# Prompt attention: sub-head scores taken from the unpadded queries on the upper and lower 64 array rows, with doubled score banks in early blocks and another VectorE order in late ones

## The chip, the cores and the metric

The kernel runs on one core of a Trainium2 chip. The metric is the device time of one execution in microseconds (us). Engines are named as in the profile: PE is TensorE, PEld its weight loads, DVE is VectorE, ACT is ScalarE, POOL is GpSimd, SP is the engine that issues most DMAs. PSUM has eight banks of 512 fp32 columns, and PE writes its products there.

## The reference

One layer of a hybrid decoder runs for a prompt of 1024 tokens and for eight sequences of four new tokens: a normalised and modulated input, one projection, differential attention beside a gated short convolution, an output projection, and a mixture of 32 experts. The change lies in the attention of the prompt:

```python
N_HEADS = 4; N_SUB = 2 * N_HEADS; HEAD_DIM = 64; Q_BLOCK = 128        # SEQ = 1024
def _diff_weights(s, lam):
    p = jax.nn.softmax(s, axis=-1)
    p = p.reshape(b, N_HEADS, 2, q, k)
    return p[:, :, 0] - lam * p[:, :, 1]

def block(args):                                   # one block of 128 queries, 8 blocks
    q_blk, i = args
    s = jnp.einsum('bqhd,bkhd->bhqk', q_blk, k) * scale
    s = jnp.where(k_pos[None, :] <= q_pos[:, None], s, -jnp.inf)
    a = _diff_weights(s, lam)
    return jnp.einsum('bhqk,bkhe->bqhe', a.astype(v.dtype), v)
```

Each head has two sub-heads with a head dimension of 64. Their two softmaxes are subtracted, and the difference is applied to the values.

## The kernel before

The program is written engine by engine: each engine has a fixed list of instructions, and semaphores order the lists. No scheduler moves anything; an engine runs its list strictly as written.

Prompt attention runs over `w` from 0 to 31, where block `i = w // 4` holds 128 queries and `h = w % 4` is a head. Block `i` looks at `128 * (i + 1)` keys, so blocks 0 to 3 have up to 512 keys (one PSUM bank per sub-head) and blocks 4 to 7 more (two banks). In the text, early means blocks 0 to 3 and late means blocks 4 to 7. For each `w`:

- PE, `scores(w, u)` (L629): one product per sub-head `u` and per 512 keys. The stationary operand is a padded query tile `qz` of 128 rows, in which the 64 rows of the other sub-head are zero, so that the product runs over all 128 rows of `kT`. POOL fills these tiles (`pad_queries`, L1589 and L1590). Scores of sub-head 0 lie in banks 0 and 1, those of sub-head 1 in banks 2 and 3.
- DVE, `maxima(w, u)`: adds the causal mask to the last 128 columns (L1235) and takes the negative row maximum (L1238).
- ACT, `exps(w, u)` (L922): the exponential into `pexp`, with its row sum.
- DVE: two reciprocals (L1257, L1258), the ratio (L1259), and the weight difference `adiff` (L1264).
- PE: transposes of `adiff` (L672); ACT: the copy to `adT` (L946); PE: `weighted_values` (L638).

PE's list for one `w` is: `scores(w+1, 0)`, `scores(w+1, 1)`, `weighted_values(w-1)`, and the transposes of `w`, which wait for `adiff` of `w`. Scores of a sub-head wait until the exponential of the same sub-head of the head before has read the bank. DVE's list for one `w` is: `maxima(w+1, 0)`; then, once both exponentials of `w` are done, reciprocals, ratio and `adiff` of `w`; then `maxima(w+1, 1)`. ACT's list is `exps(w+1, 0)`, the copy of `adT` of `w`, `exps(w+1, 1)`. Where `h == 2`, DVE also writes the normalised attention rows of the block before (`attention_rows`, L1244 and L1246), for which POOL supplies a root and ACT four sums of squares (L931); at `w == 12` DVE also builds the sample group's query tile (L1274, L1279).

Each fp32 product appears in the trace as two pairs of a weight load and a matmul pass; a transpose is one pass. The stage after prompt attention, the sample group's attention, waits on PE and on DVE for the last transposed attention rows (L644) of block 7.

Of the kernel before, what the change touches and what calls it, by code (L numbers as in the profile page):

```python
# [15 lines left out]
ALU = mybir.AluOpType  # L16
ACT = mybir.ActivationFunctionType
AX_X = mybir.AxisListType.X

P = 128  # L20
# [5 lines left out]
NT = SEQ // P + 1  # L26
TOK = SEQ + NSAMP
AW = 512
HEADS, SUBS, HD = 4, 8, 64
# [65 lines left out]
def build(nc, consts, x_prompt, x_sample, cache_k, cache_v, state_conv, page_table, c_prompt, c_sample,  # L95
# [23 lines left out]
    with ExitStack() as ctx:  # L119
        K = 1024  # L120
# [64 lines left out]
        adT = at("adT", O_H + 20 * K, [P, SEQ // P, P])  # L185
        qz = [at(f"qz{i}", O_AB + 4 * K * i, [P, 2, HEADS, P]) for i in range(2)]
        ajunk = at("ajunk", O_H + 32 * K, [P, P])
# [98 lines left out]
        cv_ps gates_sb cu_done conv_done nc_ps nc_sb nc_out ncT_done  # L286
        qz_done s_ps mask_done nmax_done exp_done adiff_done adT_ps adT_sb o_ps ssqh_done rstdh_done att_done attT_ps attT_sb
        dscore_ps page_in kseq_in0 kseq_in1 kseq_in2 vseq_in0 vseq_in1 kp_ps kp_sb qbd_done ds_ps dnew_done dmax_done dexp_done pair_done
# [216 lines left out]


        def bank(b, n=512, rows_=P):
            return psum[0:rows_, b, 0:n]
# [13 lines left out]
        def _(pe):  # L522
# [93 lines left out]

            def scores(w, u):

                i, h = divmod(w, HEADS)
                if w == 0 and u == 0:  # L620
                    pe.wait_ge(W["qz_done"], 1)
                elif h == 0 and u == 0:
                    pe.wait_ge(W["qz_done"], i + 1)
                if w >= 1:
                    pe.wait_ge(W["exp_done"], 2 * w + u - 1)
                nk = P * (i + 1)
                for a in range(0, nk, 512):
                    b = min(nk, a + 512)
                    last = mm(psum[:, 2 * u + a // 512, 0:b - a], qz[i % 2][:, u, h, :], kT[:, h, a:b], start=True, stop=True)  # L629
                last.then_inc(S["s_ps"], 1)  # L630

# [19 lines left out]
            pe.wait_ge(W["kT_sb"], NT)  # L651
            scores(0, 0)
            scores(0, 1)
            for w in range(8 * HEADS):
                i, h = divmod(w, HEADS)
                if w + 1 < 8 * HEADS:
                    scores(w + 1, 0)
                    scores(w + 1, 1)
                if w >= 1:
# [178 lines left out]
        def _(act):  # L838
# [76 lines left out]
            def exps(w, u):  # L915
                nk = P * (w // HEADS + 1)
                act.wait_ge(W["nmax_done"], 2 * w + u + 1)
                if w >= 2:
                    act.wait_ge(W["adiff_done"], w - 1)
                src = psum[:, 2 * u:2 * u + 2, :].rearrange("p b n -> p (b n)")[:, 0:nk]  # L920
                k = 2 * (w % 2) + u
                A(pe2[w % 2][:, u, 0:nk], src, ACT.Exp, bias=nm[:, k:k + 1], accum_out=ls[:, k:k + 1]).then_inc(S["exp_done"], 1)  # L922
# [180 lines left out]
        def _(dve):  # L1103
# [127 lines left out]
            def maxima(w, u):  # L1231
                i = w // HEADS
                dve.wait_ge(W["s_ps"], 2 * w + u + 1)
                diag = scores[:, u, P * i:P * i + P]
# [3 lines left out]
                RED(nm[:, k:k + 1], scores[:, u, 0:P * (i + 1)], AX_X, ALU.max, negate=True).then_inc(S["nmax_done"], 1)  # L1238

# [11 lines left out]
            for w in range(8 * HEADS):  # L1251
                i, h = divmod(w, HEADS)
                if w + 1 < 8 * HEADS:
                    maxima(w + 1, 0)
                dve.wait_ge(W["exp_done"], 2 * w + 2)
                l0, l1 = ls[:, 2 * (w % 2):2 * (w % 2) + 1], ls[:, 2 * (w % 2) + 1:2 * (w % 2) + 2]
# [286 lines left out]
        def _(pool):  # L1543
# [39 lines left out]


            def pad_queries(i):

                if i >= 2:
                    pool.wait_ge(W["s_ps"], 8 * (i - 1))
                link(nc.gpsimd.tensor_copy(qz[i % 2][0:64, 0, :, :], qT[0:64, :, P * i:P * i + P]))  # L1589
                nc.gpsimd.tensor_copy(qz[i % 2][64:P, 1, :, :], qT[64:P, :, P * i:P * i + P]).then_inc(S["qz_done"], 1)  # L1590
                pool.wait_ge(W["qz_done"], i + 1)

            pool.wait_ge(W["qT_sb"], NT)
            for i in range(2):
                link(nc.gpsimd.memset(qz[i][64:P, 0, :, :], 0.0))
                link(nc.gpsimd.memset(qz[i][0:64, 1, :, :], 0.0))
                pad_queries(i)

            pool.wait_ge(W["nc_sb"], 1)
            pool.dma_start(cp_out, nc_row[0:2, :]).then_inc(S["nc_out"], 16)  # L1600
            pool.dma_start(cs_out, nc_row[2:18, :]).then_inc(S["nc_out"], 16)
            for i in range(8):
                if i + 2 < 8:
                    if i >= 1:
                        pool.wait_ge(W["rstdh_done"], i)
                    pad_queries(i + 2)
                pool.wait_ge(W["ssqh_done"], 4 * i + 4)
                inverse_root(hrs, hss, P, SUBLN_EPS, S["rstdh_done"])
# [85 lines left out]
```

## Time and profile before

| | |
|---|---|
| median of 3 runs | 1547.0 us (1543.46 to 1553.66) |
| span of the profiled execution | 1539.1 us |
| PE busy | 1306.9 us (85%) |
| DVE busy | 744.7 us (48%) |
| ACT busy | 568.3 us (37%) |
| score products (L629), PE busy | 77.7 us, 192 passes |

The span is counted from the first to the last instruction of one execution that was taken by the profiler; for that execution no time of its own is given beside its span, and the median of the runs is 7.9 us above it. Busy shares are averages over stages with different limits. Prompt attention lies between about 484 and 648 us. In this stage PE is busy for 130.9 us of 164.5, DVE for 120.5 and ACT for 88.1, so none of the three is busy all the time. A matmul's end in the profile is modelled, and the passes of one group overlap by about 0.2 us at their ends, so the starts of successive groups tell more than the durations.

### The profile page before, as it was taken

Reading aid. Unit: us, or ns where it says so; the run is one execution under the profiler, and the core shown is the slowest. Engines: PE = TensorE matmul, PEld = TensorE weight load, DVE = VectorE, ACT = ScalarE, POOL = GpSimd, SP = SyncE. Lnnn points to the kernel's source line nnn. Section 1 sums busy time; section 2 is a strip of 40 time slices with the busy share of each in tenths; the row PEclk is TensorE's granted clock in tenths of the full one; section 3 lists DMA queues with packets and bytes.
Section 4 is the critical chain, followed back from the end, with each engine's and each line's share of the span. In section 5 each row is a group of like instructions: output and inputs, shape, how many; then the busy total and the mean of one; then the engine's idle time right before and its main releaser. Section 6 shows DMA issues by size and latency. Waiting matters only on the chain.

```text
span 1539.1 us, 20098 instructions
## 1 busy us (share of the span) xinstructions
PE 1306.9 (85%) x5769; PEld 883.9 (57%) x5770; DVE 744.7 (48%) x1101; ACT 568.3 (37%) x786; POOL 283.7 (18%) x289
## 2 busy tenths in 40 slices
PE   4879999999997799789999899638989989899920
PEld 1334444366665466566565688426767777677720
DVE  4863232201113887511011454567865556888747
ACT  4530111000001556422232122206755546777633
POOL 0020000010000111000000011112554344554424
PEclk9989999999998999999999899758999999999965
DMA  8981200011100200077664311406875765888545
GB/s 288 367 318 32 82 28 26 16 46 42 41 0 0 84 1 1 1 233 237 193 173 126 127 41 42 183 16 247 303 269 200 272 251 218 313 303 324 216 157 184
DMA packets 84544, 230.86 MB, mean 150 GB/s; under 512 B 16101, under 2 KB 28517, under 8 KB 72165
## 3 DMA queue, kind: packets, MB, share of 16 engines
q1 hardware_dynamic: 70288, 203.80, 37.6%
q0 software_dynamic: 14192, 26.24, 4.8%
q8 instruction: 36, 0.59, 0.2%
q14 instruction: 28, 0.23, 0.1%
HBM read 220.42 MB, written 34.21 MB: 165 GB/s over the span
## 4 chain that ended last, share of the span: by engine, by line
PE 64%; DVE 10%; DMA 9%; issue 7%; ACT 5%; POOL 2%; DVEq 2%; ACTq 1%; SPq 1%; POOLq 0%
PE psum L530 19%; PE psum L583 12%; PE psum L611 11%; PE psum L690 4%; DMA xg<-h_scratch,gidx 4%; PE psum L517 4%; PE psum L705 2%; PE psum L629 2%; DMA wada<-in_w_ada_dram 2%; PE psum L638 2%; DVE xgL L1493 1%; ACT pexp L922 1%; DVEq L332 1%; PE psum L672 1%; DMA wgu<-in_w_up_dram 1%
## 5 line engine op out<-in xcount | busy, mean ns | idle before, releaser
L583 PE MATMUL psum<-wqkv,hT 128*128 128x512 f32 (+1 forms) x432 | 187.5, 594 | 0.0
L611 PE MATMUL psum<-hT,wcv 128*128 128x352 f32 x576 | 170.9, 459 | 0.0
L1485 DVE TENSOR_TENSOR wguL<-wgu,wguH 128x2048 fp32r<-128x2048 f32 x64 | 146.7, 2294 | 39.9 <-ACT wguH L1034 39.2
L530 PE MATMUL psum<-wguH,xgH 128*128 128x512 f32 x320 | 130.8, 409 | 33.0 <-DVE xgL L1493 33.0
L611 PEld LDWEIGHTS psum<-hT,wcv 128*128 128x128 f32 x576 | 109.3, 190 | 60.6
L583 PEld LDWEIGHTS psum<-wqkv,hT 128*128 128x128 f32 (+1 forms) x432 | 77.8, 182 | 103.2 <-issue 103.1
L1034 ACT CAST wguH<-wgu 128x2048 fp32r<-128x2048 f32 x64 | 120.3, 1912 | 23.5 <-issue 14.2
L530 PE MATMUL psum<-wguH,xgL 128*128 128x512 f32 x320 | 126.7, 396 | 0.0
L530 PE MATMUL psum<-wguL,xgH 128*128 128x512 f32 x320 | 126.4, 395 | 0.0
L1553 POOL TENSOR_SCALAR small<-small 128x1 f32<-128x1 f32 (+3 forms) x36 | 20.1, 559 | 508.4 <-ACT ajunk L1011 213.5
L629 PE MATMUL psum<-kT,qz 128*128 128x512 f32 (+3 forms) x192 | 77.7, 520 | 19.5 <-ACT pexp L922 18.2
L530 PEld LDWEIGHTS psum<-wguH,xgH 128*128 128x128 f32 x320 | 61.2, 191 | 50.3 <-issue 38.8
L1489 DVE TENSOR_TENSOR wdnL<-wdn,wdnH 128x2048 fp32r<-128x2048 f32 x32 | 73.2, 2287 | 15.2 <-ACT wdnH L1038 14.9
L1634 POOL DMA_INDIRECT xg<-h_scratch,gidx x40 | 70.5, 1763 | 34.7 <-POOL gidx L1631 34.7
L966 ACT COPY kTp<-psum 128x512 f32<-128x512 f32 x64 | 36.7, 585 | 106.7 <-PE psum L705 106.7
L1289 DVE TENSOR_TENSOR snew<-psum,cst 32x4 f32<-32x4 f32 x8 | 1.2, 150 | 150.6 <-PE psum L713 150.6
L1640 POOL COPY sidx<-yidx 128x1 int32 (+1 forms) x40 | 42.0, 1050 | 167.8 <-ACT yrow L1059 167.5
L690 PE MATMUL psum<-vseq,aTs 128*128 128x512 f32 x128 | 68.2, 694 | 4.1 <-DVE aTs L1305 4.1
L530 PE MATMUL psum<-wdnH,hidH 128*128 128x512 f32 x160 | 66.3, 414 | 6.1 <-issue 4.1
L1038 ACT CAST wdnH<-wdn 128x2048 fp32r<-128x2048 f32 x32 | 61.1, 1909 | 26.4 <-issue 25.6
L1206 DVE TENSOR_TENSOR cuT<-psum,cg_sb 128x352 f32<-128x352 f32 (+1 forms) x12 | 6.2, 514 | 133.6 <-ACT cg_sb L908 133.6
L517 PE MATMUL psum<-kTp,qbd 128*32 128x128 f32 x512 | 66.9, 277 | 4.4 <-ACT kTp L966 4.4
(269 smaller groups left out, 2412.1 us busy)
## 6 DMA issues: line engine op xcount, KB each, us to landing
wgu<-in_w_gate_dram SPq DMA_DIRECT2D x32, 1024.0 KB, 4.9
wgu<-in_w_up_dram SPq DMA_DIRECT2D x32, 1024.0 KB, 7.5
wdn<-in_w_down_dram SPq DMA_DIRECT2D x32, 1024.0 KB, 7.4
wada<-in_w_ada_dram SPq DMA_DIRECT2D x24, 1024.0 KB, 8.2
kseq<-in_cache_k_dram SPq DMA_DIRECT2D x64, 256.0 KB, 3.0
vseq<-in_cache_v_dram SPq DMA_DIRECT2D x64, 256.0 KB
yg<-y_scratch SPq DMA_DIRECT2D x16, 512.0 KB, 4.9
wqkv<-in_w_in_dram SPq DMA_DIRECT2D x1, 6144.0 KB, 25.3
```

The source lines that it names most:

```text
L517: last = nc.tensor.matmul(psum[0:32, 2 * (s % 2) + p // 4, P * (p % 4):P * (p % 4) + P], qbd[:, s, c, :], kTp[n % 2][:, c, :], start=(c == ...
L530: ins = mm(out, r32(x(c)), r32(w(c)), start=(begin and c == 0 and k == 0), stop=(end and c == chunks - 1 and k == 2))
L583: last = mm(psum[0:n, 2 + j, :], hT[:, c, P * t:P * t + n], wqkv[:, c, AW * j:AW * j + AW], start=(c == 0), stop=(c == DC - 1))
L611: last = mm(psum[:, 3 * (n % 2) + j, 0:TB], wcv[i % 2][:, c, j, :], hT[:, c, TB * tb:TB * tb + TB], start=(c == 0), stop=(c == DC - 1))
L629: last = mm(psum[:, 2 * u + a // 512, 0:b - a], qz[i % 2][:, u, h, :], kT[:, h, a:b], start=True, stop=True)
L690: last = mm(psum[:, 6, :], aTs[s % 2][:, p, :], vseq[s % 2][:, p, :], start=(s == 0 and p == 0), stop=False)
L1034: nc.scalar.copy(r32(wguH[slot][:, g, :, :]), wgu[slot][:, g, :, :]).then_inc(S["wguH_done"], 1)
L1038: nc.scalar.copy(r32(wdnH[slot][:, :, :]), wdn[slot][:, :, :]).then_inc(S["wdnH_done"], 1)
L1485: TT(r32(wguL[slot][:, g, :, :]), wgu[slot][:, g, :, :], wguH[slot][:, g, :, :], ALU.subtract).then_inc(S["wguL_done"], 1)
L1489: TT(r32(wdnL[slot][:, :, :]), wdn[slot][:, :, :], wdnH[slot][:, :, :], ALU.subtract).then_inc(S["wdnL_done"], 1)
L1634: nc.gpsimd.indirect_dma_start(xg[b][:, :], None, h2_dram, bass.IndirectOffsetOnAxis(ap=gidx[b][:, 0:1], axis=0), bounds_check=TOK - 1, oo ...
L1640: nc.gpsimd.tensor_copy(sidx[b][:, :], yidx[:, bass.ds(j, 1)]).then_inc(S["sidx_done"], 1)
```

## The change

The padded query tiles and POOL's work on them are removed. Each score product now takes 64 rows of `qT` and of `kT` directly: sub-head 0 the rows 0 to 63, sub-head 1 the rows 64 to 127. In the program built from it, these products carry a tile size of 64 by 128 with the tile position at row 0 for sub-head 0 and at row 64 for sub-head 1; before, they had a tile size of 128 by 128. Both sub-heads are issued together, in turn for each stretch of 512 keys.

In early blocks the scores of odd `w` go to the second bank of each pair, so that `scores(w)` waits for the exponentials of `w-2` only; DVE takes both maxima of `w+1` ahead of `adiff` of `w`. In late blocks `scores(w)` waits for both exponentials of `w-1`, and DVE takes both maxima of `w+1` behind `adiff` of `w`. The numbers of products, maxima and exponentials and their lengths stay as they were. The core of the diff:

```diff
+        def score_bank(w, u):
+            return 2 * u + (w % 2 if w < 4 * HEADS else 0)
...
-            def scores(w, u):
+            def scores(w):
                 i, h = divmod(w, HEADS)
-                if w == 0 and u == 0:
-                    pe.wait_ge(W["qz_done"], 1)
-                elif h == 0 and u == 0:
-                    pe.wait_ge(W["qz_done"], i + 1)
-                if w >= 1:
-                    pe.wait_ge(W["exp_done"], 2 * w + u - 1)
+                if i >= 4:
+                    pe.wait_ge(W["exp_done"], 2 * w)
+                elif w >= 2:
+                    pe.wait_ge(W["exp_done"], 2 * w - 2)
                 nk = P * (i + 1)
                 for a in range(0, nk, 512):
                     b = min(nk, a + 512)
-                    last = mm(psum[:, 2 * u + a // 512, 0:b - a], qz[i % 2][:, u, h, :], kT[:, h, a:b], start=True, stop=True)
-                last.then_inc(S["s_ps"], 1)
+                    for u in range(2):
+                        half = slice(64 * u, 64 * u + 64)
+                        last = mm(psum[:, score_bank(w, u) + a // 512, 0:b - a], qT[half, h, P * i:P * i + P], kT[half, h, a:b], start=True, stop=True)
+                        if b == nk:
+                            last.then_inc(S["s_ps"], 1)
...
             for w in range(8 * HEADS):
                 i, h = divmod(w, HEADS)
-                if w + 1 < 8 * HEADS:
+                ahead = w + 1 < 4 * HEADS
+                if ahead:
                     maxima(w + 1, 0)
+                    maxima(w + 1, 1)
                 dve.wait_ge(W["exp_done"], 2 * w + 2)
...
                 STT(adiff[:, 0:nk], p2[:, 1, 0:nk], ratio, p2[:, 0, 0:nk], ALU.mult, ALU.add).then_inc(S["adiff_done"], 1)
-                if w + 1 < 8 * HEADS:
+                if not ahead and w + 1 < 8 * HEADS:
+                    maxima(w + 1, 0)
                     maxima(w + 1, 1)
...
-            def pad_queries(i):
-                ...
-                link(nc.gpsimd.tensor_copy(qz[i % 2][0:64, 0, :, :], qT[0:64, :, P * i:P * i + P]))
-                nc.gpsimd.tensor_copy(qz[i % 2][64:P, 1, :, :], qT[64:P, :, P * i:P * i + P]).then_inc(S["qz_done"], 1)
```

`maxima` and `exps` read the bank that `score_bank` gives.

DVE's list in an early block, one iteration of block 2 (384 keys), before. `psum<-psum,cst` is the mask, `small<-psum` the maximum:

```order
L1235 TENSOR_TENSOR psum<-psum,cst 128x128 [waits s_ps]
L1238 TENSOR_REDUCE small<-psum 128x1 [waits mask_done]
L1257 RECIPROCAL small<-small 128x1 [waits exp_done]
L1258 RECIPROCAL small<-small 128x1
L1259 SCALAR_TENSOR_TENSOR small<-small 128x1 [waits dve_step]
L1264 SCALAR_TENSOR_TENSOR adiff<-pexp_111,small 128x384 [waits adT_ps,dve_step]
L1235 TENSOR_TENSOR psum<-psum,cst 128x128 [waits s_ps]
L1238 TENSOR_REDUCE small<-psum 128x1 [waits mask_done]
```

The same iteration in the changed kernel:

```order
L1240 TENSOR_TENSOR psum<-psum,cst 128x128 [waits s_ps]
L1243 TENSOR_REDUCE small<-psum 128x1 [waits mask_done]
L1240 TENSOR_TENSOR psum<-psum,cst 128x128 [waits s_ps]
L1243 TENSOR_REDUCE small<-psum 128x1 [waits mask_done]
L1264 RECIPROCAL small<-small 128x1 [waits exp_done]
L1265 RECIPROCAL small<-small 128x1
L1266 SCALAR_TENSOR_TENSOR small<-small 128x1 [waits dve_step]
L1271 SCALAR_TENSOR_TENSOR adiff<-pexp_111,small 128x384 [waits adT_ps,dve_step]
```

The mask and maximum of sub-head 1 have moved from behind `adiff` to ahead of the reciprocals. In late blocks the same two pairs stand together behind `adiff`.

PE's list in a late block, one iteration of block 5 (768 keys), before:

```order
L629 MATMUL psum<-kT,qz_115 128x512 [waits exp_done]
L629 MATMUL psum<-kT,qz_115 128x256
L629 MATMUL psum<-kT,qz_115 128x512 [waits exp_done]
L629 MATMUL psum<-kT,qz_115 128x256
L638 MATMUL psum<-v_sb,adT 128x128 [waits adT_sb]
L638 MATMUL psum<-v_sb,adT 128x128 x4
L672 MATMUL psum<-cst,adiff 128x128 [waits adiff_done]
L672 MATMUL psum<-cst,adiff 128x128 x5
```

The same iteration in the changed kernel:

```order
L632 MATMUL psum<-kT,qT 128x512 [waits exp_done]
L632 MATMUL psum<-kT,qT 128x512
L632 MATMUL psum<-kT,qT 128x256 x2
L642 MATMUL psum<-v_sb,adT 128x128 [waits adT_sb]
L642 MATMUL psum<-v_sb,adT 128x128 x4
L675 MATMUL psum<-cst,adiff 128x128 [waits adiff_done]
L675 MATMUL psum<-cst,adiff 128x128 x5
```

Two waits for an exponential have become one, for the later of the two, ahead of all four products. In early blocks PE's list also keeps its sequence: the scores of `w+1` stand behind the transposes of `w-1`, and those wait for `adiff` of `w-1`.

## Rows read from the trace of the kernel before

**Rows 1.** window table, two stretches of prompt attention: us, busy us per engine, granted clock (PEclk), DMA
```profile
490.80:500.00 9.20, 7.31 (x26) 5.28 (x26) 5.78 (x27) 4.03 (x20) 0.00 (x0) 0.50 0.01 2
562.00:584.00 22.00, 20.36 (x107) 13.99 (x105) 17.49 (x42) 13.61 (x31) 3.89 (x7) 1.00 0.00 1
```

**Rows 2.** timeline, a plain early iteration, DVE and PE: start us, us, engine, line, operation
```profile
528.62 0.62 DVE L1264 SCALAR_TENSOR_TENSOR adiff<-pexp,small 128x384 f32<-128x384 f32 x1
...
529.29 0.55 PE L672 MATMUL psum<-cst,adiff 128*128 128x128 f32 x3 [1.04 <-DVE adiff L1264]
...
529.68 1.02 PE L629 MATMUL psum<-kT,qz 128*128 128x512 f32 x2
...
530.74 0.30 DVE L1235 TENSOR_TENSOR psum<-psum,cst 128x128 f32<-128x128 f32 x1 [0.57 <-PE psum L629]
...
531.07 0.69 DVE L1238 TENSOR_REDUCE small<-psum 128x1 f32<-128x512 f32 x1
...
531.68 0.15 DVE L1257 RECIPROCAL small<-small 128x1 f32<-128x1 f32 x1
...
532.18 0.75 DVE L1264 SCALAR_TENSOR_TENSOR adiff<-pexp,small 128x512 f32<-128x512 f32 x1
...
532.85 0.29 DVE L1235 TENSOR_TENSOR psum<-psum,cst 128x128 f32<-128x128 f32 x1
```

**Rows 3.** timeline, one late iteration (768 keys): PE, its weight loads (PEld), ACT
```profile
573.85 1.56 PE L629 MATMUL psum<-kT,qz 128*128 128x512 f32 x4 [0.49 <-ACT pexp L922]
574.38 0.19 PEld L629 LDWEIGHTS psum<-kT,qz 128*128 128x128 f32 x1 [0.24 <-issue]
...
575.24 1.50 PE L638 MATMUL psum<-v_sb,adT 128*128 128x128 f32 x12
...
576.58 0.82 PE L672 MATMUL psum<-cst,adiff 128*128 128x128 f32 x6
...
577.43 0.80 ACT L946 COPY adT<-psum 128x768 f32<-128x768 f32 x1 [1.72 <-PE psum L672]
...
578.13 0.91 ACT L922 ACTIVATE pexp<-psum,small 128x768 f32<-128x768 f32 x1
...
579.18 0.30 PEld L629 LDWEIGHTS psum<-kT,qz 128*128 128x128 f32 x2 [0.89 <-ACT pexp L922]
```

**Rows 4.** timeline, DVE, the iteration before rows 2, with the attention rows
```profile
523.55 0.62 DVE L1264 SCALAR_TENSOR_TENSOR adiff<-pexp,small 128x384 f32<-128x384 f32 x1
...
525.95 0.16 DVE L1244 TENSOR_TENSOR small<-small 128x4 f32<-128x4 f32 x1 [0.97 <-POOL small L1555]
```

**Rows 5.** instruction groups kept apart by shape, 484 to 648 us: count, busy us, mean ns
```profile
L1238 DVE TENSOR_REDUCE small<-psum 128x1 f32<-128x768 f32 x8 | 7.7, 957 | 0.3
...
L1238 DVE TENSOR_REDUCE small<-psum 128x1 f32<-128x512 f32 x8 | 5.5, 691 | 0.3
...
L1238 DVE TENSOR_REDUCE small<-psum 128x1 f32<-128x128 f32 x8 | 2.3, 291 | 0.3
```

**Rows 6.** timeline, PE, sample stage: two array shapes in turn
```profile
657.21 1.06 PE L517 MATMUL psum<-kTp,qbd 128*32 128x128 f32 x8
658.21 0.66 PE L705 MATMUL psum<-cst,kseq 128*128 128x128 f32 x4
658.79 1.06 PE L517 MATMUL psum<-kTp,qbd 128*32 128x128 f32 x8
```

**Rows 7.** timeline, DVE, the last three weight differences
```profile
623.65 1.29 DVE L1264 SCALAR_TENSOR_TENSOR adiff<-pexp,small 128x1024 f32<-128x1024 f32 x1
630.50 1.28 DVE L1264 SCALAR_TENSOR_TENSOR adiff<-pexp,small 128x1024 f32<-128x1024 f32 x1
636.32 1.28 DVE L1264 SCALAR_TENSOR_TENSOR adiff<-pexp,small 128x1024 f32<-128x1024 f32 x1
```

**Rows 8.** instructions of one line (L690): ns min/median/max
```profile
L690 PE MATMUL psum<-vseq,aTs x128: 592/592/1223, 681.0 to 853.1; 128*128 128x512 f32 x128
```

**Rows 9.** instructions of one line (L692)
```profile
L692 PE MATMUL psum<-vnew,aTs x16: 587/640/692, 689.7 to 854.2; 4*128 4x512 f32 x16
```

More of the change, by code:

```diff
@@ L185, in build @@
         adT = at("adT", O_H + 20 * K, [P, SEQ // P, P])
-        qz = [at(f"qz{i}", O_AB + 4 * K * i, [P, 2, HEADS, P]) for i in range(2)]
         ajunk = at("ajunk", O_H + 32 * K, [P, P])
@@ L286, in build @@
         cv_ps gates_sb cu_done conv_done nc_ps nc_sb nc_out ncT_done
-        qz_done s_ps mask_done nmax_done exp_done adiff_done adT_ps adT_sb o_ps ssqh_done rstdh_done att_done attT_ps attT_sb
+        s_ps mask_done nmax_done exp_done adiff_done adT_ps adT_sb o_ps ssqh_done rstdh_done att_done attT_ps attT_sb
         dscore_ps page_in kseq_in0 kseq_in1 kseq_in2 vseq_in0 vseq_in1 kp_ps kp_sb qbd_done ds_ps dnew_done dmax_done dexp_done pair_done
@@ L651, in _ @@
             pe.wait_ge(W["kT_sb"], NT)
-            scores(0, 0)
-            scores(0, 1)
+            pe.wait_ge(W["qT_sb"], NT)
+            scores(0)
             for w in range(8 * HEADS):
@@ L656, in _ @@
                 if w + 1 < 8 * HEADS:
-                    scores(w + 1, 0)
-                    scores(w + 1, 1)
+                    scores(w + 1)
                 if w >= 1:
@@ L919, in exps @@
                     act.wait_ge(W["adiff_done"], w - 1)
-                src = psum[:, 2 * u:2 * u + 2, :].rearrange("p b n -> p (b n)")[:, 0:nk]
+                b = score_bank(w, u)
+                src = psum[:, b:2 * u + 2, :].rearrange("p b n -> p (b n)")[:, 0:nk]
                 k = 2 * (w % 2) + u
@@ L1233, in maxima @@
                 dve.wait_ge(W["s_ps"], 2 * w + u + 1)
-                diag = scores[:, u, P * i:P * i + P]
+                lo = 512 * (score_bank(w, u) - 2 * u)
+                diag = scores[:, u, lo + P * i:lo + P * i + P]
                 TT(diag, diag, C("mask"), ALU.add).then_inc(S["mask_done"], 1)
@@ L1237, in maxima @@
                 k = 2 * (w % 2) + u
-                RED(nm[:, k:k + 1], scores[:, u, 0:P * (i + 1)], AX_X, ALU.max, negate=True).then_inc(S["nmax_done"], 1)
+                RED(nm[:, k:k + 1], scores[:, u, lo:lo + P * (i + 1)], AX_X, ALU.max, negate=True).then_inc(S["nmax_done"], 1)
             def attention_rows(i):
@@ L1582, in _ @@
                 pool.dma_start(vo, v_sb[:, t, :] if t < NT - 1 else vs_row[0:n, :]).then_inc(S[f"kv_out{t % 2}"], 16)
-            def pad_queries(i):
-                if i >= 2:
-                    pool.wait_ge(W["s_ps"], 8 * (i - 1))
-                link(nc.gpsimd.tensor_copy(qz[i % 2][0:64, 0, :, :], qT[0:64, :, P * i:P * i + P]))
-                nc.gpsimd.tensor_copy(qz[i % 2][64:P, 1, :, :], qT[64:P, :, P * i:P * i + P]).then_inc(S["qz_done"], 1)
[L1591 to L1597, printed above, removed]
             pool.wait_ge(W["nc_sb"], 1)
@@ L1602, in _ @@
             for i in range(8):
[L1603 to L1606, printed above, removed]
+                if i >= 1:
+                    pool.wait_ge(W["rstdh_done"], i)
                 pool.wait_ge(W["ssqh_done"], 4 * i + 4)
```

## The prediction

> **What bounds the kernel now.** The change touches prompt attention alone, so I read that stage and not the shares of the whole page. First the table of busy time by stretch: in block 5 PE is busy for 20.36 of 22.00 us, DVE for 17.49 and ACT for 13.61, at a granted clock of 1.00 [rows 1]. No engine is always busy, so the length of an iteration is that of a loop that runs through several engines. Then the timeline, to find the loops.
>
> In an early block the loop is DVE and PE in turn [rows 2]. `adiff` starts at 528.62 and takes 0.62; PE starts the transposes at 529.29, having waited for it, and behind them the scores of sub-head 0 at 529.68 (two passes, 1.02); DVE, which had waited 0.57 for them, masks at 530.74, reduces at 531.07, goes on to the reciprocals at 531.68 and to the next `adiff` at 532.18. That is 3.56 us. The maxima of sub-head 1 follow at 532.85, after `adiff`, while PE transposes: they cost nothing there.
>
> In a late block the loop is PE and ACT [rows 3]. The exponential of sub-head 1 frees its bank; PE computes the scores of sub-head 1 from 573.85, the weighted values from 575.24, the transposes from 576.58; ACT copies them at 577.43 and takes the next exponential of sub-head 1 at 578.13; at 579.18 PE starts the next scores. That is 5.33 us. The scores of sub-head 0 are not in this loop: PE computes them while ACT copies.
>
> The next stage needs the last attention rows on PE and DVE, so what this stage gains or loses reaches the end. No DMA is moved, removed or made to wait otherwise. POOL's work on the padded tiles, two copies per block, is off both loops, and I cost its removal at nothing: what covers it is POOL's own waiting; the one time DVE waits for POOL, 0.97 us per block [rows 4], it waits for the root behind ACT's squares, not for the padding.
>
> **Early blocks.** PE's list still has the scores of `w+1` behind the transposes of `w-1`, which wait for `adiff` of `w-1`. The second bank therefore lets nothing start earlier: the wait for the exponential goes, the wait for `adiff` ahead of it on the same engine stays. But DVE now takes both maxima before the next `adiff`, so the second pair moves from beside the transposes into the loop. Its price is mask start to next instruction, 530.74 to 531.68, or 0.94 us at 512 keys [rows 2]. The reduction takes 691 ns at 512 keys and 291 at 128 [rows 5], a step of 0.13 per 128 keys, so the pair costs 0.54, 0.67, 0.81 and 0.94 in blocks 0 to 3. This holds for the plain iterations, counted by the keys of the head ahead: 2 at 128, 3 at 256, 3 at 384, 2 at 512, or 1.1 + 2.0 + 2.4 + 1.9 = 7.4 us. In an iteration with the attention rows the loop is longer anyway, 523.55 to 528.62 or 5.07 us [rows 2, 4], through the squares, POOL's root and the attention rows on DVE; I take the three of these as unchanged, and likewise the two (in blocks 0 and 3) in which DVE works for another stage. The first head of block 4 gives something back: its maxima now stand behind `adiff`, about 1.1 us (0.94 and one step and a half).
>
> **Late blocks.** The scores of sub-head 0 now wait for the later exponential, and so come into the loop. How long the two sub-heads take together, no row shows, since no product there runs on 64 rows. One pass of 512 columns lasts 0.43 (weight load 0.19 and 0.24 until the next) [rows 3]; shorter ones go by their length. Sub-head 1 alone takes four passes, 1.28 us in block 5. The upper bound is that nothing overlaps: 1.28 more there, and 1.07, 1.28, 1.49 and 1.71 in blocks 4 to 7. The lower is that the two halves of the array work fully side by side: 0 more. I take a value between: PE issues passes in the order of its list, and both passes of sub-head 0 come ahead of both of sub-head 1, so the first pass of sub-head 1 can start when the second of sub-head 0 does. Three passes of 512 then follow each other where one sub-head alone has two: 0.43 more in each late iteration. This is my choice, nearer to the lower end because the halves are disjoint rows and the outputs disjoint banks. The Trainium skill (TensorE: Matmul & The Clock Gate, Part 3: Packing small matmuls) says that matmuls on different row groups run at the same time, that they start and end in program order, and gives 3.07 times for four tiles; no run here shows it yet, and by it the added pass would be 0 to 0.43, by the rows of the trace up to 1.71.
>
> PE also has to change its array shape before and after each pair of scores. The sample stage alternates two shapes [rows 6]: twelve passes of 128 columns take 1.58 us from 657.21 to 658.79, while twelve of one shape take 1.34, 575.24 to 576.58 [rows 3]. Two changes cost 0.24, and I take 0.24 per late iteration and 0.12 per plain early one, where only the first lies in the loop. Its bounds are 0 and twice that.
>
> DVE's new order hides in the late loop: `adiff` starts once the exponential is done and ends before the scores; both maxima then run beside the weighted values and transposes. The end is another matter: in the kernel before, the last `adiff` comes 5.82 us after the one before it, against 6.85 [rows 7], since no maxima of a further head stand ahead of it. That saving of 1.0 goes, because now none ever stand ahead.
>
> **The sum.** Early: 7.4 + 10 x 0.12 - 1.1 = 7.5. Late: 16 x (0.43 + 0.24) + 1.0 = 11.7. Together 19 us on the span of 1539.1, which makes 1558. The median of the runs, 1547.0, stands 7.9 above that span, and the forecast for the median is 1566 us.
>
> **Rivals.**
>
> No overlap. The passes of both sub-heads follow one another. For it: every row shows passes one after the other. Late: 16 x (1.39 + 0.24) + 1.0 = 27.1, where 1.39 is the mean of the four blocks; with the early 7.5 it is 34.6, or 1582 us. Chance 0.22.
>
> Full overlap. The two halves run as two independent arrays. Late: 16 x 0.24 + 1.0 = 4.8; with 7.5 it is 12.3, or 1559 us. Against it: the order of the passes. Chance 0.15. The Trainium skill (TensorEngine Tiling (Array Packing), Theoretical Speedup) gives up to two times for a contraction of 64 or less, which would be this rival.
>
> Short passes, not slower. A pass on 64 rows takes half as long as one on 128, so that both sub-heads take less than one did. It decides from the point where the two together need less than sub-head 1 alone, 1.28 in block 5. Then DVE's order ends the late loop: reciprocals to `adiff` 0.5, `adiff` 0.95, two pairs of 0.33 + 0.88 at 768 keys [rows 2, 5], and the last exponential 1.05 [rows 3], with hand-overs about 5.0 against 5.33, so late blocks gain at most 0.3 each, some 3 in all with the changes of shape. Early, two half passes less per plain iteration return 2.6 of 7.5. The sum is about +3, or 1550 us. Against it: four rows with 512 columns take a median of 640 ns, 128 rows 592 [rows 8, 9], so fewer rows did not make a pass shorter. Chance 0.08. It also shows a floor: even scores that took no time would leave the added maxima in one loop and DVE's order in the other, so I see no mechanism that is faster by over 1%, and give it 0.03.
>
> A lower clock. PE now idles longer in each iteration. In block 0 the granted clock was 0.50, PE at its lower level of 1.2 GHz, with PE busy for 7.31 of 9.20 us, while in block 5 it was 1.00, the level of 2.4 GHz [rows 1]. If it stayed low through block 3, the transposes and two passes in the early loop, about 1.2 us, would double in ten iterations: 12 more, 1578 us. Through the whole stage the late loop would add its PE part, some 3.7, sixteen times: near 1640. Against it: PE stays over half busy, without long gaps. Chance 0.08 for both. The Trainium skill (TensorE: Matmul & The Clock Gate, Part 1) says that the clock follows how busy PE has been; the two stretches agree with that.
>
> **How the numbers follow.** The forecast has the remaining chance, 0.44; its own range, with the changes of shape free or at twice their price, is 1561 to 1571. The range 1554 to 1584 takes in full overlap, no overlap and the milder clock case, and leaves out the short passes, the worst clock and the faster case, under 0.2. A measurement of this kernel tells a change from none at about 1%, 15.5 us, which lies at 1562.5. Slower: 0.34 of the forecast, no overlap 0.22 and the clock 0.08, so 0.64. Same: 0.10 of the forecast, full overlap 0.15 and short passes 0.08, so 0.33. Faster: 0.03.
>
> **What would show it.** In the profile after: in an early block `adiff` should follow both maxima, 4.4 to 5.0 us after the one before at 512 keys instead of 3.56, with DVE idle only while PE transposes and computes scores. In block 5 the weighted values should start 1.7 to 2.0 us after the scores (no overlap: 2.6; full overlap: 1.3 to 1.5), and the iteration should last about 6.0. The granted clock from block 1 on should be as before. I am wrong if the second maxima turn out to run beside PE's transposes, which would need scores of `w+1` before `adiff` of `w-1`, or if a pass on 64 rows is much shorter than 0.43.

## The result, and the profile after

| | before | changed kernel |
|---|---|---|
| median, runs side by side (4 and 4) | 1545.2 us | 1568.3 us (1564.7 to 1572.3) |
| ratio, 95% interval | 1 | 1.0146 (1.0091 to 1.0201) |
| span of the profiled execution | 1539.1 us | 1562.8 us |
| first `adiff` to that of head 16 (the early blocks) | 58.0 us | 76.4 us |
| `adiff` of head 16 to the last (the late blocks) | 85.3 us | 91.6 us |
| score products, PE busy, 192 passes | 77.7 us | 49.7 us |

The change makes the kernel 1.5% slower, within 3 us of the forecast of 1566. The two parts are not the forecast's parts, though: it had 7.5 us for the early blocks and 11.7 for the late ones, and the profile shows 18.4 and 6.2. (The rest of the span's 23.7 lies outside: the first `adiff` comes 2.1 us later, and what follows the last one takes 3.0 less.)

**Early blocks.** The table of busy time by stretch of the changed kernel, to be read beside the first of [rows 1] (columns as there):

```profile
510.00:520.00 10.00, 7.37 (x26) 4.11 (x26) 5.34 (x20) 5.22 (x21) 1.23 (x2) 0.50 0.78 236
...
530.00:540.00 10.00, 7.53 (x28) 4.33 (x26) 6.04 (x20) 4.81 (x18) 1.21 (x2) 0.59 0.00 0
...
550.00:560.00 10.00, 8.40 (x29) 4.58 (x28) 5.88 (x20) 5.52 (x17) 0.19 (x1) 0.57 0.01 2
...
570.00:580.00 10.00, 6.19 (x44) 4.53 (x44) 6.97 (x16) 5.22 (x13) 0.00 (x0) 1.00 0.00 0
```

and the same stretches of the kernel before:

```profile
510.00:520.00 10.00, 6.82 (x30) 3.96 (x30) 7.36 (x26) 5.16 (x18) 2.46 (x4) 1.00 0.75 224
...
530.00:540.00 10.00, 7.26 (x32) 3.85 (x30) 8.47 (x26) 4.88 (x13) 0.00 (x0) 1.00 0.01 2
```

The clock column is the news. Before, PE has the upper level of 2.4 GHz in both stretches; now it has the lower, 1.2 GHz, until about 538 us, and both in turn until about 569. The timeline of one plain early iteration, DVE and PE, answers to [rows 2]:

```profile
527.84 0.62 DVE L1271 SCALAR_TENSOR_TENSOR adiff<-pexp,small 128x384 f32<-128x384 f32 x1
...
528.51 0.90 PE L675 MATMUL psum<-cst,adiff 128*128 128x128 f32 x3 [1.66 <-DVE adiff L1271]
...
529.35 1.65 PE L632 MATMUL psum<-kT,qT 64*128 64x384 f32 x4
...
531.03 0.30 DVE L1240 TENSOR_TENSOR psum<-psum,cst 128x128 f32<-128x128 f32 x1 [2.57 <-PE psum L632]
531.36 0.56 DVE L1243 TENSOR_REDUCE small<-psum 128x1 f32<-128x384 f32 x1
531.84 0.29 DVE L1240 TENSOR_TENSOR psum<-psum,cst 128x128 f32<-128x128 f32 x1
...
532.16 0.56 DVE L1243 TENSOR_REDUCE small<-psum 128x1 f32<-128x384 f32 x1
...
532.64 0.15 DVE L1264 RECIPROCAL small<-small 128x1 f32<-128x1 f32 x1
...
533.14 0.62 DVE L1271 SCALAR_TENSOR_TENSOR adiff<-pexp,small 128x384 f32<-128x384 f32 x1
```

This is 5.30 us from `adiff` to `adiff`. Both pairs of maxima stand in the loop, as predicted: 531.03 to 532.64. But DVE now also waits 2.57 us for the scores, where it had waited 0.57. Some 1.5 of this belongs to the new order, which leaves DVE nothing to do there (the same wait is 1.48 at the upper level, in e4). The other 1.1 is the clock: PE's transposes and passes run at the lower level (0.90 for three transposes that took 0.55).

**Late blocks.** The timeline of one iteration of block 5, to be read beside [rows 3]:

```profile
591.09 0.16 DVE L1264 RECIPROCAL small<-small 128x1 f32<-128x1 f32 x1 [1.43 <-ACT pexp L926]
...
591.61 1.02 DVE L1271 SCALAR_TENSOR_TENSOR adiff<-pexp,small 128x768 f32<-128x768 f32 x1
592.70 0.30 DVE L1240 TENSOR_TENSOR psum<-psum,cst 128x128 f32<-128x128 f32 x1
...
594.03 0.90 ACT L926 ACTIVATE pexp<-psum,small 128x768 f32<-128x768 f32 x1 [2.50 <-DVE small L1243]
594.24 0.96 DVE L1243 TENSOR_REDUCE small<-psum 128x1 f32<-128x768 f32 x1
...
594.92 0.79 ACT L950 COPY adT<-psum 128x768 f32<-128x768 f32 x1
595.60 0.91 ACT L926 ACTIVATE pexp<-psum,small 128x768 f32<-128x768 f32 x1
...
596.65 0.30 PEld L632 LDWEIGHTS psum<-kT,qT 64*128 64x128 f32 x4 [2.25 <-ACT pexp L926]
596.65 1.56 PE L632 MATMUL psum<-kT,qT 64*128 64x512 f32 x8 [2.02 <-ACT pexp L926]
...
597.19 0.19 PEld L632 LDWEIGHTS psum<-kT,qT 64*128 64x128 f32 x2 [0.23 <-issue]
...
597.62 0.19 PEld L632 LDWEIGHTS psum<-kT,qT 64*128 64x128 f32 x2 [0.23 <-issue]
598.14 1.42 PEld L642 LDWEIGHTS psum<-v_sb,adT 128*128 128x128 f32 x12 [0.33 <-issue]
```

Eight passes start at 596.65, and the weighted values follow at 598.14, 1.49 us later. Four passes of one sub-head took 1.39 in [rows 3]. Weight loads come in pairs. So the two halves of the array overlap fully, where the forecast had 1.7 to 2.0 us. The iteration takes 5.54 us against 5.33, and PE waits 2.02 us in it. The loop is no longer PE and ACT. It is DVE (reciprocals, `adiff`, four operations of the maxima) and then ACT, where the copy of `adT` stands ahead of the second exponential. PE's scores are only just out of it: DVE's mask follows `adiff` at 592.70 without a wait, but the weighted values had started only at 592.60, so the scores were ready hardly sooner.

### The profile page after: what moved, and what is told of

The parts are those of the page before. It is cut to its first block, busy times and chain, and to the rows that moved or that the text cites. A ratio compares the mean times of both kernels' runs of the same rounds, so it can differ in the third digit from the quotient of the medians.

```text
span 1562.8 us, 20066 instructions
## 1 busy us (share of the span) xinstructions
PE 1299.0 (83%) x5769; PEld 878.4 (56%) x5770; DVE 746.7 (48%) x1101; ACT 568.7 (36%) x786; POOL 262.8 (17%) x269
## 4 chain that ended last, share of the span: by engine, by line
PE 64%; DVE 12%; DMA 8%; issue 6%; ACT 5%; DVEq 2%; POOL 2%; ACTq 1%; SPq 1%; POOLq 0%
PE psum L533 20%; PE psum L586 12%; PE psum L614 11%; PE psum L693 4%; PE psum L520 4%; DMA xg<-h_scratch,gidx 4%; PE psum L632 3%; PE psum L708 2%; DMA wada<-in_w_ada_dram 2%; ACT pexp L926 2%; DVE small L1243 2%; DVE xgL L1501 2%; DVEq L331 1%; DMA wgu<-in_w_up_dram 1%; PE psum L687 1%
## 5 line engine op out<-in xcount | busy, mean ns | idle before, releaser
L632 PE MATMUL psum<-kT,qT 64*128 64x512 f32 (+3 forms) x192 | 49.7, 632 | 31.1 <-ACT pexp L926 29.9
L926 ACT ACTIVATE pexp<-psum,small 128x128 f32<-128x128 f32 (+7 forms) x64 | 47.6, 744 | 62.7 <-DVE small L1243 62.7
```

The lines of the kernel that those rows point to most:

```text
L632: last = mm(psum[:, score_bank(w, u) + a // 512, 0:b - a], qT[half, h, P * i:P * i + P], kT[half, h, a:b], start=True, stop=True)
```

## The experiments

In four of them PE's clock is what matters, so the table has the granted clock of 510 to 520 us, in the early blocks. Each ratio is against runs of the kernel before on the same chip.

| run | median us | ratio (95%) | early us | late us | clock |
|---|---|---|---|---|---|
| before (profile) | | | 58.0 | 85.3 | 1.00 |
| changed kernel | 1568.3 | 1.0146 (1.0091 to 1.0201) | 76.4 | 91.6 | 0.50 |
| e1, padded products in the new order | 1588.4 | 1.0254 (1.0226 to 1.0281) | 68.3 | 116.4 | 1.00 |
| e2, 64-row products in the old order | 1564.3 | 1.0099 (1.0063 to 1.0135) | 70.8 | 88.1 | 0.50 |
| e3, old DVE order in early blocks | 1558.2 | 1.0062 (1.0022 to 1.0102) | 62.0 | 93.3 | 0.50 |
| e4, filler on 128 rows | 1551.6 | 1.0030 (1.0002 to 1.0058) | 67.2 | 89.9 | 1.00 |
| e5, the same filler on 64 rows | 1576.6 | 1.0190 (1.0134 to 1.0245) | 78.5 | 94.5 | 0.50 |
| e6, sub-heads one after the other in PE's list | 1567.0 | 1.0128 (1.0070 to 1.0186) | 74.5 | 94.5 | 0.50 |
| e7, early as before, late as changed | 1552.4 | 1.0034 (1.0006 to 1.0061) | 57.7 | 96.2 | 1.00 |
| e8, two heads ahead, both exponentials first | 1539.4 | 0.9925 (0.9892 to 0.9959) | 49.7 | 82.9 | 1.00 |
| e9, early as e8, late as before | 1541.9 | 0.9969 (0.9943 to 0.9995) | 50.7 | 85.4 | 1.00 |

Early and late are read from the starts of `adiff` as in the first table, in one profiled execution each.

**e1: the new order with padded products.**

```diff
-    last = mm(psum[:, score_bank(w, u) + a // 512, 0:b - a], qT[half, h, P * i:P * i + P], kT[half, h, a:b], ...)
+    last = mm(psum[:, score_bank(w, u) + a // 512, 0:b - a], qz[i % 2][:, u, h, :], kT[:, h, a:b], ...)
```

> The changed kernel, but each score product runs again over 128 rows of a padded query tile (POOL fills the tiles); order, waits, banks and DVE's list as changed. Theory: in the changed kernel the passes of the two sub-heads run at the same time on the two halves of the array. Then here they follow one another: in block 5 the weighted values start 2.6 us after the scores instead of 1.5, each late iteration grows by 0.9 to 1.1 us, late blocks by about 16 to 20 us, 1580 to 1588 us in all if early blocks stay as in the changed kernel. Rival 1, the products overlap little and the late loop is DVE's alone: within 4 us of the changed kernel. On the clock: if it stays low in blocks 0 to 3 because the products use 64 rows, it is 1.00 here from block 1 on and early blocks are 8 us shorter; if because PE has too little to do, it depends on how much denser PE becomes, and may rise too.

Without the overlap a late iteration in block 5 takes 6.62 us where the 64-row products take 5.54 (e4), 1.08 more, and in block 7 8.63 against 7.05. These undisturbed iterations are the price of no overlap that the prediction worked out, 1.28 and 1.71, less about 0.2 for the changes of array shape, which e1 doesn't have. So the overlap is real: in this order it is worth 0.9, 1.1, 1.3 and 1.6 us per iteration in blocks 4 to 7, some 19 us over the 15 iterations. The time is just above what was expected, and the late blocks are 26.5 us above e4's: in five late iterations the granted clock fell for 3 to 4 us each, and that makes up the rest. It fell once more at the end of the early blocks, from 554 to 561 us.

e1 also prices the new order by itself, since its products are those of before. Its plain early iterations at the upper level are 0.67 us longer than before at 256 keys, 0.80 at 384 and 0.93 at 512; the prediction had 0.67, 0.81 and 0.94 for the second pair of maxima.

**e2: 64-row products in the old order, with the old waits.**

```diff
-    last = mm(psum[:, 2 * u + a // 512, 0:b - a], qz[i % 2][:, u, h, :], kT[:, h, a:b], ...)
+    last = mm(psum[:, 2 * u + a // 512, 0:b - a], qT[64 * u:64 * u + 64, h, P * i:P * i + P], kT[64 * u:64 * u + 64, h, a:b], ...)
```

> The kernel before, but each score product takes 64 rows directly, with the old separate waits, banks and DVE's old list; no padding on POOL. Theory: the waits keep the sub-heads apart, so nothing overlaps; the loops are those of the kernel before plus at most two changes of array shape per late iteration (0.24 us), 1545 to 1553 us. The granted clock rises at the end of block 0 as before, since PE idles as little as before. Rival 1: the clock is low because of 64-row products, then it stays at 0.50 through block 2 or 3 here too, and the time is 1555 to 1562 us.

Slower than expected, by 2 us even than rival 1, which has the cause: the early blocks take 70.8 us against 58.0, with DVE's order untouched, and the clock stays at the lower level until about 543 us. The late blocks, at the upper level, lose 2.7 us in 15 iterations, 0.18 each, which is the price of the changes of shape. (Half of it stands between the scores and the weighted values in block 5: the four passes of sub-head 1 on one half take 1.48 us there, against 1.39 before.) The stretches of e2:

```profile
510.00:520.00 10.00, 10.00 (x25) 5.46 (x25) 6.53 (x25) 5.28 (x22) 1.23 (x2) 0.50 0.78 226
520.00:530.00 10.00, 10.00 (x27) 5.81 (x28) 5.50 (x19) 4.35 (x13) 0.00 (x0) 0.50 0.20 65
530.00:540.00 10.00, 10.00 (x26) 5.37 (x25) 6.10 (x20) 4.49 (x19) 1.53 (x2) 0.50 0.00 0
```

PE is busy all the time here, and the clock stays at the lower level, where the kernel before, with the same order and padded products, had the upper one (table above). e1 is the opposite:

```profile
510.00:520.00 10.00, 5.40 (x30) 3.94 (x29) 7.15 (x26) 5.52 (x22) 2.46 (x4) 1.00 0.75 233
520.00:530.00 10.00, 5.75 (x29) 4.05 (x30) 6.06 (x21) 4.31 (x13) 0.00 (x0) 1.00 0.24 71
530.00:540.00 10.00, 6.45 (x32) 4.11 (x31) 6.85 (x22) 5.75 (x21) 2.62 (x4) 1.00 0.00 0
```

There PE idles for four tenths of the time at the upper level. So PE's idle time alone is not what keeps the clock down in the early blocks; what e2 and the changed kernel share is the products on 64 rows.

**e3: the old DVE order in early blocks.**

```diff
                 if ahead:
                     maxima(w + 1, 0)
-                    maxima(w + 1, 1)
...
+                if w + 1 < 8 * HEADS:
                     maxima(w + 1, 1)
```

> The changed kernel, with DVE's old order in blocks 0 to 3 alone: first maxima, weight difference, second maxima. Theory: the second maxima leave the early loop (about 7 us), and PE, denser again, gets its full clock near the end of block 0 (about 8 us more): 1551 to 1557 us. Rival 1, the low clock comes from the 64-row products: only the 7 us return, 1559 to 1563 us, with the clock still at 0.50. Rival 2, the second maxima run hidden and only the clock costs: no more than 2 us return unless the clock rises.

At the upper level, in block 2, an iteration takes 3.41 us (before 3.22, e4 4.20). So the second maxima cost 0.8 in the loop, as the prediction had it (0.81 at 384 keys), and the rest is put down to the shape, 0.19 against 0.12 (e4 is 0.19 above e1 as well). The clock is still low to 522 us: the DVE order isn't its cause, though the clock rises sooner here than in the changed kernel.

**e4: filler on 128 rows.** Two products whose results nobody reads, at the end of PE's list for each early head:

```diff
+                if i < 4:
+                    for _ in range(2):
+                        mm(psum[:, 5, 0:256], kT[:, 0, 0:P], kT[:, 0, 0:256], start=True, stop=True)
                 pe.wait_ge(W["adiff_done"], w + 1)
```

> The changed kernel, with two added products (128 rows, 256 columns, four passes, into a bank that nothing reads) on PE in each iteration of blocks 0 to 3, where PE waits for the weight difference. They compute nothing that is used. Theory: PE idles less, the clock rises to 1.00 near the end of block 0, and early blocks take 6 to 10 us less, although PE does more: 1558 to 1563 us. Rival 1, the clock stays low whatever PE has to do beside 64-row products: clock 0.50 and the time equal or up to 5 us longer. Rival 3, the clock rises but early blocks are bound by DVE and ACT alone: clock 1.00 and the time within 3 us of the changed kernel.

More work makes the kernel faster: 1551.6 against 1568.3. The clock is 1.00 from 500 us on:

```profile
510.00:520.00 10.00, 7.50 (x41) 4.49 (x42) 6.12 (x22) 5.64 (x22) 1.30 (x2) 1.00 0.76 231
520.00:530.00 10.00, 7.45 (x41) 4.66 (x40) 6.66 (x23) 5.30 (x19) 0.00 (x0) 1.00 0.01 2
530.00:540.00 10.00, 7.33 (x38) 4.38 (x38) 6.85 (x21) 4.97 (x15) 1.60 (x2) 1.00 0.00 0
```

A plain iteration of block 2, DVE:

```profile
521.84 0.62 DVE L1274 SCALAR_TENSOR_TENSOR adiff<-pexp,small 128x384 f32<-128x384 f32 x1
523.93 0.30 DVE L1243 TENSOR_TENSOR psum<-psum,cst 128x128 f32<-128x128 f32 x1 [1.48 <-PE psum L632]
...
526.04 0.62 DVE L1274 SCALAR_TENSOR_TENSOR adiff<-pexp,small 128x384 f32<-128x384 f32 x1
```

That is 4.21 us. In the kernel before it is 3.22, from here to the first line of [rows 4]:

```profile
520.34 0.62 DVE L1264 SCALAR_TENSOR_TENSOR adiff<-pexp,small 128x384 f32<-128x384 f32 x1
```

The early blocks take 9.2 us less than in the changed kernel, as expected, but the time lies below the expected 1558 to 1563, and not all of the 16.7 us is shown to come from this stage: the stage accounts for 10.8, 9.2 early and 1.6 late. Against the kernel before it is 13.8 us longer, while the runs differ by 0.30%, some 5 us. In e4's profiled execution, the fastest of its ten, what follows the stage takes 892.7 us; in all other profiles it takes 898 to 907. Why was not found.

**e5: the same filler on 64 rows.**

```diff
-                        mm(psum[:, 5, 0:256], kT[:, 0, 0:P], kT[:, 0, 0:256], start=True, stop=True)
+                        mm(psum[:, 5, 0:256], kT[0:64, 0, 0:P], kT[0:64, 0, 0:256], start=True, stop=True)
```

> Two extra products of 256 columns per early head whose results are not used, as in e4_filler, but on array rows 0 to 63 only; everything else as in the changed kernel, and PE as busy as in e4_filler. Theory A (the early clock is low because the products run on 64 rows, not because PE idles): the granted clock stays near 0.50 until about 530 us as in the changed kernel, early adiff starts 4.9 to 5.6 us apart at 384 and 512 keys, time 1566 to 1576 us. Theory B (PE's idle time keeps it low): clock 1.00 from about 500 us as in e4_filler, adiff 3.9 to 4.2 apart, time 1549 to 1556 us.

```profile
510.00:520.00 10.00, 10.00 (x30) 5.36 (x28) 4.38 (x16) 3.28 (x13) 0.00 (x0) 0.50 0.74 205
520.00:530.00 10.00, 10.00 (x38) 6.06 (x36) 6.41 (x23) 4.90 (x19) 1.23 (x2) 0.67 0.37 111
```

The list of PE is the same as in e4, instruction for instruction; only the rows differ. The clock stays at the lower level until about 527 us, and the time is 25 us longer, of which this stage shows 15.9 (11.3 early). With e2 and the kernel before, this shows for the start of these blocks that the rows decide: on 64 rows the clock rises late. The other runs agree. All with padded products in early blocks (before, e1, e7, e8, e9) have the upper level before 506 us, and none of those with 64-row products and no filler on 128 rows (the changed kernel, e2, e3, e5, e6) has it before 520. (That PE's busy share is higher in e5 than in e4 is a consequence: at the lower level each pass takes longer.)

**e6: the sub-heads one after the other in PE's list.**

```diff
-                for a in range(0, nk, 512):
-                    b = min(nk, a + 512)
-                    for u in range(2):
-                        half = slice(64 * u, 64 * u + 64)
+                for u in range(2):
+                    half = slice(64 * u, 64 * u + 64)
+                    for a in range(0, nk, 512):
+                        b = min(nk, a + 512)
```

> In late blocks PE's list holds both stretches of keys of sub-head 0 and then both of sub-head 1, instead of the two sub-heads in turn for each stretch. If the overlap of the two halves needs them next to each other in the list (issue in order, as the prediction had it), only one product of each meets its partner: the weighted values in block 5 start about 1.9 to 2.2 us after the scores instead of 1.49, each late iteration is 0.2 to 0.6 longer, time 1572 to 1578 us. If PE keeps both halves supplied whatever the order: 1.5 us, time 1564 to 1572 us as the changed kernel.

In block 5, PE and its loads:

```profile
586.29 0.31 PEld L632 LDWEIGHTS psum<-kT,qT 64*128 64x128 f32 x4 [1.97 <-ACT pexp L926]
586.29 1.57 PE L632 MATMUL psum<-kT,qT 64*128 64x512 f32 x8 [1.57 <-ACT pexp L926]
...
586.83 0.20 PEld L632 LDWEIGHTS psum<-kT,qT 64*128 64x128 f32 x2 [0.23 <-issue]
587.25 0.20 PEld L632 LDWEIGHTS psum<-kT,qT 64*128 64x128 f32 x2 [0.23 <-issue]
587.79 1.19 PEld L642 LDWEIGHTS psum<-v_sb,adT 128*128 128x128 f32 x10 [0.33 <-issue]
```

From the scores to the weighted values it is 1.50 us, as in the changed kernel (1.49), although all four passes of sub-head 0 now stand ahead of those of sub-head 1. Had sub-head 1's first pass begun only with the last of sub-head 0, the three passes before that one, two of 512 columns and one of 256 or some 1.07 us, would have been added. So each half runs what is next for it. (The late blocks as a whole take 94.5 us because the clock fell in three iterations; the others are as long as in e4.)

**e7: early blocks as before, late blocks as changed.**

```diff
+                if i < 4:
+                    ...                      # padded product per sub-head, its own wait, as before
+                    return
+                pe.wait_ge(W["exp_done"], 2 * w)
                 for a in range(0, nk, 512):
                     ...                      # 64-row products, as in the changed kernel
```

> Early blocks exactly as in the kernel before (padded 128-row products, its order and banks), late blocks exactly as in the changed kernel. It prices the late part alone. If the halves overlap fully there: 4 to 6 us above before, 1550 to 1553 us, each late adiff as far apart as in e4_filler (5.54 in block 5). If the late part costs what the prediction summed (11.7): 1558 us. Theory A on the clock says that the early clock is that of before, 1.00 from about 511 us; if something else in the changed kernel lowers it, it stays near 0.50 to 530 us and the time is 1558 to 1565 us.

The clock is 1.00 at 510 us, and the early blocks take 57.7 us, as before. The whole costs 0.34% (0.06 to 0.61), about 5 us. In its profiled execution the late blocks take 96.2, more than e4's 89.9 with the same code: in four of the 15 iterations the clock fell for a moment, and these take 1.3 to 1.7 us longer than their neighbours; without them it is 89.9 too. One such place, heads 21 and 22:

```profile
578.00:580.00 2.00, 0.15 (x2) 0.15 (x4) 0.56 (x3) 1.80 (x5) 0.00 (x0) 1.00 0.00 0
580.00:582.00 2.00, 2.00 (x8) 0.84 (x8) 1.29 (x3) 0.00 (x0) 0.00 (x0) 0.55 0.00 0
582.00:584.00 2.00, 2.00 (x13) 1.60 (x10) 1.46 (x3) 0.18 (x1) 0.00 (x0) 0.59 0.00 0
584.00:586.00 2.00, 1.23 (x12) 0.99 (x10) 0.96 (x1) 1.55 (x4) 0.00 (x0) 1.00 0.00 0
```

It fell after PE had stood idle for some 2 us, as it does, for 1.6 to 2.3 us, in every iteration of this late loop but the last. The changed kernel has one such iteration (head 27, 7.93 us against 6.29 in e4), e3 two, e5 and e6 three each, e1 five, and e4, with the same idle time, none. There is none either in e8, where PE idles for 1.3 to 1.7 us, or before and in e2 and e9, where it idles for 0.1 to 0.5.

**e8: two heads ahead.** Padded products in early blocks; scores and both maxima of head `w + 2` are taken during head `w`, which the second bank allows; late blocks with 64-row products, and on ACT both exponentials of the next head ahead of the copy:

```diff
-                if w + 1 < 8 * HEADS:
-                    scores(w + 1)
+                if w + 2 < 4 * HEADS:
+                    scores(w + 2)
+                elif 4 * HEADS <= w + 1 < 8 * HEADS:
+                    scores(w + 1)
...
                     exps(w + 1, 0)
+                    exps(w + 1, 1)
                 act.wait_ge(W["adT_ps"], w + 1)
                 ...                          # the copy to adT
-                if w + 1 < 8 * HEADS:
-                    exps(w + 1, 1)
```

> Early blocks: padded 128-row products, with scores and both maxima taken two heads ahead, which is what a second bank allows; late blocks: 64-row products as in the changed kernel, ACT takes both exponentials of the next head before the copy to adT. If the early loop is DVE's list alone then (no PE in it), a plain early iteration is 2.8 to 3.3 us at 384 and 512 keys instead of 3.2 to 3.6, and the late iteration 5.1 to 5.3 in block 5 instead of 5.54: time 1539 to 1546 us, level with or just below before. If the copy of adT, now later on ACT, comes into the late loop, late iterations stay at 5.5 or grow: 1548 to 1556 us.

It beats both kernels. DVE in an early iteration of block 2:

```profile
516.66 0.62 DVE L1278 SCALAR_TENSOR_TENSOR adiff<-pexp,small 128x384 f32<-128x384 f32 x1
...
517.20 0.29 DVE L1249 TENSOR_TENSOR psum<-psum,cst 128x128 f32<-128x128 f32 x1
...
518.32 0.56 DVE L1252 TENSOR_REDUCE small<-psum 128x1 f32<-128x384 f32 x1
...
518.79 0.15 DVE L1271 RECIPROCAL small<-small 128x1 f32<-128x1 f32 x1
...
519.30 0.62 DVE L1278 SCALAR_TENSOR_TENSOR adiff<-pexp,small 128x384 f32<-128x384 f32 x1
```

No row of DVE has a wait in it: 2.64 us, DVE's list alone, where it was 3.22 before. Late, in block 5, the end of ACT's part:

```profile
569.02 0.90 ACT L936 ACTIVATE pexp<-psum,small 128x768 f32<-128x768 f32 x1 [0.21 <-DVE small L1252]
...
569.91 0.79 ACT L961 COPY adT<-psum 128x768 f32<-128x768 f32 x1
570.05 0.16 DVE L1271 RECIPROCAL small<-small 128x1 f32<-128x1 f32 x1 [1.06 <-ACT pexp L936]
```

The copy now runs behind the exponential and beside DVE, and the iteration takes 5.16 us instead of 5.54. PE's work in it is the same, so the loop of the changed kernel's late blocks was indeed DVE and ACT with the copy in it.

**e9: e8's early blocks with the late blocks of before.**

```diff
+                for u in range(2):
+                    pe.wait_ge(W["exp_done"], 2 * w + u - 1)
+                    ...                      # padded products in late blocks, and the old DVE and ACT orders
```

> Early blocks as in e8_two_ahead_padded (padded products, two heads ahead), late blocks exactly as in the kernel before (padded products, its waits and orders). It asks whether the 64-row products have any part in what e8 gains. If the gain is the early order alone, the stage gains the 8.3 us by which e8's first sixteen heads are shorter than before's (49.7 against 58.0) and late heads take 85.3 as before: 1538 to 1542 us. If e8's late blocks (82.9 against 85.3, with 64-row products side by side and both exponentials ahead of the copy) carry their part, e9 is 2 to 3 us above e8 on the same runs of before: a ratio of 0.994 to 0.996 where e8 had 0.9925.

The early blocks take 50.7 us and the late ones 85.4, as before. The ratio is 0.9969, a little above the 0.994 to 0.996 expected if e8's late blocks have a part in its gain, while the time lies within the 1538 to 1542 expected if they have none. The intervals of e8 and e9 overlap slightly, so the runs alone don't tell them apart; the profiles say 2.5 us for the late part.

## Why the prediction was right or wrong

**The total** was right: 1568.3 against 1566, inside the range and slower by over 1%. Two of its steps failed in opposite directions.

**Early, the second maxima: right.** Both maxima stand ahead of the reciprocals, and the second bank lets nothing start earlier, since PE's list holds the scores behind the transposes. At the upper level a plain iteration of block 2 grows from 3.22 to 4.21 us (e4), 0.99 where 0.93 was summed: the maxima take 0.80 of it (e1), 0.81 in the sum, and the shape 0.19, 0.12 in the sum. The credit of 1.1 at the first head of block 4 was wrong: heads 15 and 16 together take 8.95 in e4 and 9.22 before, a gain of 0.3, for most of what the first of the two iterations saves, the second pays. Early blocks cost 9.2 us in e4 against the 7.5 predicted.

**Early, the clock as before: failed.** This was the rival "a lower clock", priced at 12 us and given 0.08 with its worse form. The changed kernel's early blocks cost 18.4 us, e4's 9.2; the 9.2 between them is the clock, since e4 differs in nothing but the filler that keeps it up. Of these, 5.9 lie in the first ten iterations, before the late rise at 538 us, and 3.3 in the six behind, where the clock fell twice more (545 to 559 and 562 to 569 us). Such a fall doesn't need 64-row products: e1 has one with padded products, and what brings it about was not tried. The argument against the rival was that PE stays over half busy without long gaps. That looked at the wrong thing: e2 and e5 have PE busy all the time at the lower level, e1 has it idle for four tenths at the upper one. The Trainium skill (TensorE: Matmul & The Clock Gate, Part 1) lets the clock follow how busy PE has been. By the busy shares alone that accounts for neither e2 nor e1; the runs differ in the rows of the products. Why the late blocks reach the upper level with 64-row products all the same was not tried; the weighted values and the transposes there, all on 128 rows, grow with the keys.

**Late, overlap in the order of the list: failed.** The step reads "the first pass of sub-head 1 can start when the second of sub-head 0 does", 0.43 per iteration, with full overlap held against "the order of the passes". Full overlap is what came (1.49 us for eight passes), and e6 shows that the order doesn't matter. The Trainium skill (TensorE: Matmul & The Clock Gate, Part 3: Packing small matmuls) says that matmuls on different row groups run at the same time, which the trace bears out, and that they start and end in program order. By that rule e6 would have needed the estimated 1.07 us more, so here the measurement, 1.50 against 1.49, decides against it. A pass itself is no shorter on 64 rows: 641 ns on average with 512 columns between 575 and 605 us, against 619 on 128 rows in the kernel before, as the prediction argued against its rival "short passes".

**Late, shape changes and the end: right in size.** 0.24 per iteration and 1.0 at the end give the 4.8 us of the full-overlap rival; e4 shows 4.6, with 1.2 at the end. But the 0.24 per iteration isn't what it was taken for. The shapes cost 0.18 in the old loop (e2). In the new one PE waits 2 us, and its length is set by DVE and ACT with the copy ahead of the second exponential, which happens to come out 0.2 longer (e8 takes 0.38 off by moving the copy). The removal of POOL's padding, costed at nothing, was not tried by itself; e2 has it, and loses no more than the 0.18. The changed kernel's late blocks stand at 6.2 instead of 4.6 because of the one iteration in which the clock fell.

**The sum by what the runs showed:** 9.2 early, 9.2 for the clock, 4.6 late and 1.6 for the one fall of the clock are 24.6 us in the profile; the runs differ by 23.1. Taken together, the two rivals that came true would have made 7.5 + 12 + 4.8 = 24.3, that is 1571 us. The forecast was nearer only because its errors cancelled: the passes too dear by 6.9, the clock free. That it came within 3 us was luck in this part; that the kernel became slower by the second maxima and not faster by the overlap was foreseen.

## What to carry to other kernels

When products that the array could run side by side are the subject, ask first whether PE is in the loop at all: here the overlap took 28 us off the busy time of the score products, and the loop went over to DVE and ACT. A second buffer pays only if some list starts earlier for it; with the same doubled banks and padded products one order of the early blocks lost 10 us (e1, some 3 of them by a fall of the clock) and the other, two heads ahead, gained 8 (e8). And read the granted clock of every stretch of a changed kernel: useful work on fewer rows can cost the clock that dummy work on all rows keeps.

## What was not expected of the hardware

- Eight passes on two halves of the array take 1.49 us where four on one half take 1.48 (e2), in either order of the list (e6).
- The same 32 filler products bring PE to 2.4 GHz by 500 us on 128 rows and leave it at 1.2 GHz until about 527 us on 64. The early blocks differ by 11.3 us, and the runs by 25, of which 9 lie outside this stage and are not explained.
- In late blocks of some executions the clock falls for 3 to 4 us after PE stood idle for 2 us, at 1.3 to 1.7 us each. The same idle time leaves it up in e4. What decides was not found.
